# Second one-hots of a spread written by VectorE in pairs of tokens, on one core of a Trainium2 chip

### What does this kernel compute?

```python
q = (xb @ w_query).reshape(tb, PEER_HEADS, 2, PEER_KEY_DIM // 2)
s = jnp.einsum('thpd,hpnd->thpn', q, sub_keys)
top_s, top_i = lax.top_k(s, PEER_TOPK)
...
gate = jax.nn.softmax(best_s, axis=-1)
u = jnp.take(expert_down, eid, axis=0)
act = jax.nn.gelu(jnp.einsum('thkd,td->thk', u, xb))
v = jnp.take(expert_up, eid, axis=0)
return jnp.einsum('thk,thkd->td', gate * act, v)
```

### Which lines change?

In the first spread VectorE writes four of a group's eight second one-hots instead of three, in a layout in pairs of tokens (`paired2`: the two tokens of a pair lie side by side for each key); ScalarE writes the other four as before. In the first pass, which makes the spread of chunk 1, ScalarE still writes all eight in the plain layout. In the second and third pass VectorE writes all eight in pairs, in one operation between its two writes for `hot1`, and ScalarE writes none. TensorE reads the tokens that lie in pairs with a stride of two elements as its stationary operand.

```diff
@@ -53,7 +53,7 @@
 SGROUPS = DT // TG
 RGROUPS = SGROUPS // ROUNDS
 
-ON_DVE = 3
+ON_DVE = 4
 
 TURN = 16
 
@@ -157,6 +157,8 @@
         parts = sb("parts", [P, DT // 2, PARTS, 2], BF16)
         away = sb("away", [P, DT])
         hot2 = sb("hot2", [P, 2, TG, NK], BF16)
+
+        paired2 = hot2.rearrange("p k (t u) n -> p k t (u n)", u=2).rearrange("p k t (n u) -> p k t n u", u=2)
         iotab = sb("iotab", [P, NK], BF16)
         silz = sb("silz", [P, DC, N_ADA - 1 + QUAD])
         fold = sb("fold", [P, N_ADA])
@@ -744,14 +746,15 @@
                                   stop=not start, skip_group_check=True)
                 return z
 
-            def spread_group(grp, k):
+            def spread_group(grp, k, pairs=0):
 
                 pe.wait_ge(hot_ready, grp + 1)
                 pe.wait_ge(hot2_ready, grp + 1)
                 pe.wait_ge(spread_free, grp + 1)
                 for t in range(TG):
                     for c in range(PARTS):
-                        m = pe.matmul(tps[:, k, t * CK:(t + 1) * CK], hot2[:, k, t, :], hot1[:, c, k, t // 2, :, t % 2],
+                        m = pe.matmul(tps[:, k, t * CK:(t + 1) * CK], paired2[:, k, t // 2, :, t % 2] if t < pairs else hot2[:, k, t, :],
+                                      hot1[:, c, k, t // 2, :, t % 2],
                                       start=(c == 0), stop=(c == PARTS - 1))
                 m.then_inc(spread_done, 1)
 
@@ -775,13 +778,13 @@
                             half_landed(n // 2 % 4, n // 8)
                         bank_free(n)
                     expert_tile(n // 4 % 2, n % 4, range(4 * half, 4 * half + 4))
-                    spread_group(g + layer * CHUNKS * SGROUPS, g % 2)
+                    spread_group(g + layer * CHUNKS * SGROUPS, g % 2, ON_DVE)
 
                 def spread_step(it, c, j):
 
                     if c < CHUNKS:
                         n = it * BODY + j
-                        spread_group(n + (layer * CHUNKS + c) * SGROUPS, j % 2)
+                        spread_group(n + (layer * CHUNKS + c) * SGROUPS, j % 2, TG if c > 1 else 0)
 
                 def dots_tile(tile, j):
 
@@ -1143,7 +1146,7 @@
                 for t in of:
                     i = act.activation(hot2[:, k, t, :], iotab[:, :], ACT.Abs, bias=away[:, bass.ds(token + t, 1)])
                 i.then_inc(away_set, 1)
-                act.wait_ge(away_set, n + 1)
+                act.wait_ge(away_set, g + ((layer * 2 + c) * SGROUPS + 1))
                 at = slice(of.start, of.stop)
                 act.activation(hot2[:, k, at, :], hot2[:, k, at, :], ACT.Relu, bias=1.0, scale=-1.0).then_inc(hot2_ready, 1)
 
@@ -1191,7 +1194,7 @@
 
                 for c in range(CHUNKS):
 
-                    if c + 1 < CHUNKS:
+                    if c == 0:
                         hot2_group(layer, c + 1, 0, 0, 0, range(TG))
                     if c:
                         act.wait_ge(coef_t_ready, layer * TILES + c * CK + 2)
@@ -1206,7 +1209,7 @@
                             tile_gelu(layer, tile + c * CK, j, func)
                         if c + 1 < CHUNKS and tile:
                             taken(layer, c, tile - 1)
-                        if c + 1 < CHUNKS and tile + 1 < CK:
+                        if c == 0 and tile + 1 < CK:
                             hot2_group(layer, c + 1, tile + 1, (tile + 1) % 2, (tile + 1) * TG, range(TG))
                         for q in row_dots_at(c, j):
                             row_gelu(layer, it * PASS_UNITS[c] + (FIRST_UNIT[c] + q // 2), q % 2, func)
@@ -1663,7 +1666,7 @@
                 link(v.tensor_copy(parts[:, :, 1, :], in_pairs(rest)))
                 link(v.tensor_tensor(parts[:, :, 2, :], in_pairs(rest), parts[:, :, 1, :], ALU.subtract))
 
-            def hot_group(layer, c, g, k, token, pair, both=False):
+            def hot_group(layer, c, g, k, token, pair, seconds=0):
 
                 first = (layer * CHUNKS + c) * SGROUPS
                 tok, pair = bass.ds(token, TG), bass.ds(pair, TG // 2)
@@ -1671,10 +1674,12 @@
                 v.tensor_tensor(onehot1[:, k, :, :, :], bcast(iota2[:, c * CK:(c + 1) * CK, :], 1, [P, TG // 2, CK, 2]),
                                 bcast(keys[:, 0, tok].rearrange("p (t u) -> p t u", u=2), 2, [P, TG // 2, CK, 2]),
                                 ALU.is_equal).then_inc(hot1_set, 1)
-                if both:
-                    some = [P, ON_DVE, NK]
-                    v.tensor_tensor(hot2[:, k, 0:ON_DVE, :], bcast(iotab[:, :], 1, some),
-                                    bcast(keys[:, 1, bass.ds(token, ON_DVE)], 2, some), ALU.is_equal)
+                if seconds:
+                    some = [P, seconds // 2, NK, 2]
+                    i = v.tensor_tensor(paired2[:, k, 0:seconds // 2, :, :], bcast(iota2[:, :, :], 1, some),
+                                        bcast(keys[:, 1, bass.ds(token, seconds)].rearrange("p (t u) -> p t u", u=2), 2, some), ALU.is_equal)
+                    if seconds == TG:
+                        i.then_inc(hot2_ready, 1)
                 v.wait_ge(hot1_set, g + (first + 1))
                 box = [P, TG // 2, PARTS, CK, 2]
                 v.tensor_tensor(hot1[:, :, k, :, :, :].rearrange("p c t n u -> p t c n u"), bcast(onehot1[:, k, :, :, :], 2, box),
@@ -1707,7 +1712,7 @@
                 gate_parts(job)
                 with v.Fori(0, ROUNDS) as it:
                     for g in range(RGROUPS):
-                        hot_group(layer, 0, it * RGROUPS + g, g % 2, it * (RGROUPS * TG) + g * TG, it * (RGROUPS * TG // 2) + g * TG // 2, True)
+                        hot_group(layer, 0, it * RGROUPS + g, g % 2, it * (RGROUPS * TG) + g * TG, it * (RGROUPS * TG // 2) + g * TG // 2, ON_DVE)
 
                         u, h = it + ROUTED, g // 4
                         if g % 4 == 0:
@@ -1732,7 +1737,8 @@
                         for j in range(TURN):
                             tile = it * TURN + j
                             if c + 1 < CHUNKS:
-                                hot_group(layer, c + 1, tile, j % 2, it * (TURN * TG) + j * TG, it * (TURN * TG // 2) + j * TG // 2)
+                                hot_group(layer, c + 1, tile, j % 2, it * (TURN * TG) + j * TG, it * (TURN * TG // 2) + j * TG // 2,
+                                          TG if c else 0)
                             if c:
                                 tile_coefs(layer, first, c, tile, j)
                             elif not last or j + LEAD < TURN:
```

### Where does the old version spend its time?

The page is one execution under the profiler, slowest core; times in us unless marked ns, Lnnn a source line. Parts: engine busy times, 40 slices in busy tenths (PEclk is TensorE's granted clock), DMA queues, the critical chain, the costliest instruction groups (busy, mean ns, idle before and its releaser), DMA issues.

```text
span 3448.8 us, 48108 instructions
## 1 busy us (share of the span) xinstructions
PE 3270.0 (95%) x16200; PEld 1958.9 (57%) x16200; DVE 2237.7 (65%) x4848; ACT 1210.2 (35%) x3239; POOL 833.4 (24%) x686
## 2 busy tenths in 40 slices
PE   8989998899999999989999899999899999999996
PEld 4445557656666666655445444445755666666664
DVE  1064598998887776772134400169899878777677
ACT  1141105886555550011021100110589545555001
POOL 0000043433333333420000000014343333333332
PEclk9999999999999999989998999999999999999998
DMA  4153227999999999982211122222799999999997
GB/s 153 74 195 148 84 76 269 357 413 395 418 416 411 401 403 420 421 353 82 85 49 55 49 73 73 73 98 81 283 359 410 398 408 411 413 401 402 418 414 315
DMA packets 129964, 927.42 MB, mean 269 GB/s; under 512 B 14848, under 2 KB 15744, under 8 KB 18208
## 3 DMA queue, kind: packets, MB, share of 16 engines
q0 software_dynamic: 73728, 536.90, 38.1%
q1 hardware_dynamic: 52416, 377.51, 27.6%
q10 hardware_dynamic: 3680, 11.36, 0.9%
HBM read 923.59 MB, written 2.12 MB: 268 GB/s over the span
## 4 chain that ended last, share of the span: by engine, by line
PE 55%; DMA 15%; issue 9%; DVE 8%; ACT 1%; DVEq 1%; POOL 1%; POOLq 0%; ACTq 0%
PE proj L545 18%; DMA ring<-in_experts,idx 15%; PE proj L800 14%; PE obk L791 7%; PE proj L537 5%; PE proj L725 4%; PE tps L754 3%; DVE xn L1652 3%; DVE ring L1635 3%; PE proj L861 1%; PE obk L901 1%; POOL ring L453 1%; ACT hT L1153 1%; DVE hT L1680 0%; PE obk L702 0%
## 5 line engine op out<-in xcount | busy, mean ns | idle before, releaser
L453 POOL DMA_INDIRECT ring<-in_experts,idx x512 | 688.7, 1345 | 1243.6 <-DVE xn L1652 1134.3
L800 PE MATMUL proj<-wring,hT 128*128 128x512 f32 x2048 | 952.1, 608 | 19.8 <-DVE hT L1694 17.3
L1635 DVE SCALAR_TENSOR_TENSOR ring<-ring,xn 128x1024 f32<-128x1024 f32 x512 | 609.0, 1221 | 173.9 <-DMA ring<-in_experts,idx 173.3
L791 PE MATMUL obk<-hT,wring 128*128 128x256 f32 x3072 | 694.2, 379 | 0.0
L791 PEld LDWEIGHTS obk<-hT,wring 128*128 128x128 f32 x3072 | 583.5, 190 | 159.5 <-issue 87.5
L1652 DVE SCALAR_TENSOR_TENSOR xn<-ring,coef,xn 128x1024 f32<-128x1024 f32 x512 | 628.7, 1280 | 20.4 <-DVE coef L1642 0.3
L800 PEld LDWEIGHTS proj<-wring,hT 128*128 128x128 f32 x2048 | 378.0, 192 | 405.5 <-issue 377.2
L1144 ACT ACTIVATE hot<-iotab,away 128x128 bf16<-128x128 bf16 x1856 | 567.3, 391 | 0.1
L545 PE MATMUL proj<-hT,wring 128*128 128x512 f32 x1216 | 530.6, 594 | 2.4 <-ACT hT L995 1.4
L545 PEld LDWEIGHTS proj<-hT,wring 128*128 128x128 f32 x1216 | 230.1, 191 | 283.2 <-issue 280.8
L474 POOL TENSOR_TENSOR ring<-ring 128x2048 bf16<-128x2048 bf16 x14 | 56.8, 4059 | 1311.5 <-DVE ring L1595 1311.5
(11 more groups left out here) (267 smaller groups left out, 2142.5 us busy)
## 6 DMA issues: line engine op xcount, KB each, us to landing
wring<-in_slabs SPq DMA_DIRECT2D x356, 1024.0 KB
ring<-in_experts,idx POOLq DMA_INDIRECT x512
x_res<-in_x SPq DMA_DIRECT2D x4, 512.0 KB, 7.8
ring<-in_keys ACTq DMA_DIRECT2D x2, 1024.0 KB, 9.7
out<-x_res SPq DMA_DIRECT2D x4, 512.0 KB, 2.6
ring<-ada_rows ACTq DMA_DIRECT2D x1, 1536.0 KB, 6.5
ring<-in_norm_pre ACTq DMA_DIRECT2D x2, 512.0 KB, 6.3
ring<-ada_rows ACTq DMA_DIRECT2D x1, 1024.0 KB, 19.2
```

The lines of the kernel that those rows point to most:

```text
L453: pool.indirect_dma_start(rows[:, r, :], None, d[f"experts{layer + 1}"], bass.IndirectOffsetOnAxis(idx[:, k, r:r + 1], 0)).then_inc(row[r] ...
L791: m = pe.matmul(obk[:, j % 2, 0:DT], wring[:, k, at + c * P:at + (c + 1) * P], hT[:, c, GB * P:T], start=(c == 0), stop=(c == DC - 1))
L800: m = pe.matmul(proj[:, 2 * b + c, :], coefs[:, b * P:(b + 1) * P], wring[:, k, at + c * 512:at + (c + 1) * 512], start=False, stop=False, ...
L1635: v.scalar_tensor_tensor(rows[:, r, 0:D], rows[:, r, 0:D], 1.0, xn[:, r % GB, :], ALU.mult, ALU.mult, accum_out=dots[:, r:r + 1]).then_inc ...
```

### What were the times without the change?

| | |
|---|---|
| median of 3 runs (lowest to highest) | 3450.12 us (3438.13 to 3452.81) |
| the profiled execution: its own time, and its span | 3450.64 us, 3448.8 us |
| TensorE: busy share of the span, instructions | 95%, 16200 |
| VectorE | 65%, 4848 |
| ScalarE | 35%, 3239 |
| GpSimd | 24%, 686 |
| mean rate of the DMA | 269 GB/s |

### What did the forecast say?

The prediction took VectorE to bound the first spread, with ScalarE just behind, and the transfers to limit the second and third pass. 8 us off and 2 on made about 6 us off: 3444 us, range 3415 to 3520.

### Faster or slower?

About level: a run takes 0.24% less time than it did.

| | before | with the change |
|---|---|---|
| median of 20 runs (lowest to highest) | 3450.3 us (3438.13 to 3458.42) | 3439.65 us (3431.17 to 3447.99) |
| ratio, 95% interval | | 0.9976 (0.9968 to 0.9984) |
| span of the profiled execution | 3448.8 us | 3446.1 us |

The kernel is faster by about 0.24%: by the ratio that is 8.3 us, with an interval from 5.5 to 11.0 us; the medians lie 10.65 us apart. The profiled execution of after is one of the longer ones, so its span says little; its stages say more.

What follows compares the result with a forecast made beforehand.

Steps and rivals of the forecast that it cites:

- The price of the pairwise write: VectorE's second one-hots in pairs: four about 420 ns in the first spread, eight about 690 ns in the later passes.
- VectorE sets the pace in the first spread, with ScalarE just behind: First spread: VectorE busy 96.63 of 100 us bounds it, ahead of PE at 90.45 and ScalarE at 89.00.
- 8 us off in the first spread: First spread: 130 ns less a group on VectorE, over 32 groups and two layers about 8 us off.
- 2 us on in the passes: Second and third pass: VectorE's added work mostly goes into idle time; 2 us net charged over both layers.
- ScalarE's freed time in the passes: Second and third pass: ScalarE loses about 4 us a group of busy time, but was only half busy.
- The sum: Whole kernel: 8 us off and 2 on, about 6 us off, giving 3444 us.
- The way to slower, weights read with a stride of two: PE's reads of second one-hots: 30 ns longer each would add some 115 us, 3565 us; chance of slower 0.35.

### Why was the prediction right, and where its terms were off?

The main cause: in the first spread VectorE works almost without a gap (88.93 of 90 us, before and after) and sets the pace, and its write of second one-hots went from 550 ns (three tokens, plain) to 418 ns (four tokens in pairs). The stage fell from 95.4 to 89.6 us in layer one and to 89.7 in layer two. About 3.6 of these 5.8 us are there with the cheaper write alone; the others came at the ends of the stage and needed ScalarE's dropped activation. With the first spread alone changed the kernel ran at 0.9955 (0.9941 to 0.997) of the time before. Moving the one-hots of the second and third pass to VectorE is the other part, and it costs: alone it ran at 1.0017 (1.0007 to 1.0028). Both together gave 0.9976 (0.9968 to 0.9984).

- **The price of the pairwise write.** Predicted: about 420 ns for four one-hots and 690 ns for eight, by the slope of two rows that were already in pairs (the slope itself gives 683). Measured: 418 and 685 ns. In the plain layout four took 685 ns. So an element more costs 1.05 ns in the plain layout (550 ns for 384, 685 for 512) and 0.52 ns in pairs (418 ns for 512, 685 for 1,024). The Trainium skill, "VectorE: DVE Perf Modes", section "What auto-detection actually checks", says that a two-source operation takes a doubled mode if every tensor is 16-bit with a step of one. In the plain layout the key is repeated along the row, a step of zero; in pairs two neighbours are distinct. The halved cost of an element agrees with that.
- **VectorE sets the pace in the first spread, with ScalarE just behind.** Right. The 100 us from which this was read (VectorE busy 96.63) reach some 40 us into the first pass, but inside the stage it holds as well: of 90 us before the change VectorE was busy 88.93, ScalarE 79.58 and TensorE 77.30. A round of four groups went from 11.89 to 11.36 us, 133 ns a group, which is the whole difference of the two writes. With ScalarE's fifth activation put back the round stayed at 11.35 us; with the four one-hots in the plain layout it rose to 12.42 us.
- **8 us off in the first spread: too little.** The stages gave 11.5 us in all. Eight rounds at 0.53 us are 4.2 us a layer, as predicted. The prediction left out the ends of the stage. The last handover from TensorE through ScalarE to VectorE came 1.0 us sooner: from the start of the last matmuls to ScalarE's move it fell from 1.81 to 0.79 us, and with ScalarE's fifth activation put back it was 2.30 us. The opening round became 1.05 us shorter in layer one, from 11.73 to 10.68 us, twice what the pace gives; with the fifth activation back it was 11.46 us. So ScalarE's lighter load, which the prediction took only as what does not stop the gain, had a part in it: with that activation back, 3.6 of the 5.8 us remained.
- **2 us on in the passes: too little.** Alone they cost about 6 us (0.0017 of 3448.2). The prediction rightly named the place, TensorE's wait for the first one-hots in the second pass, but took most of it to be hidden since the transfers were the limit. Less of it was hidden than that: with the passes changed alone that wait rose from 10.5 to 14.5 us in layer one and from 12.0 to 15.4 us in layer two. In the whole change the transfers were as full as before (DMA share 0.99 from 795 to 1050 us in both kernels), and the second pass still became longer. VectorE's wait for gathered rows fell by only about 6 us there with the passes changed alone (34.2 to 28.2), so it took up only a part of the added writes. In the third pass, where TensorE was busy 239.74 of 240 us before the change, the stage then moved by less than a microsecond.
- **ScalarE's freed time in the passes is worth nothing.** Right. It was busy 50.84 us of 100 in the second pass and is now busy 8.72, and the pass did not get shorter. Per group that is about 3.4 us, where the prediction counted about 4 by adding up mean durations, which overlap.
- **The sum: in part luck.** About 6 us off was forecast. Read from the stages and from the passes alone, the two terms are 11.5 us off and about 6 on, together 5.5 us off: each was about 4 us too small, and the errors cancelled. Measured were 3439.65 us for the forecast 3444, 10.65 us off by the medians and 8.3 us (5.5 to 11.0) by the ratio. What exceeds 5.5 us is placed in no stage; the stages are read from one execution of each kernel.
- **The way to slower, weights read with a stride of two, did not come.** 576 matmuls took 18.3 us against 18.2, and a weight load 97 ns against 96. The Trainium skill, "TensorE: Matmul & The Clock Gate", section "Weight-path perf modes — Fast Weight Load (FWL) and DoubleRow", lists the read pattern of fast weight loads as "packed or strided". The rows fit that: both patterns take the same time within about 1%.

What stays open: why ScalarE started its last move of the first spread 1 to 1.5 us late with five activations a group and not with four. That the added wait in the second pass comes from the place of the new write on VectorE, ahead of the first one-hots, is read from the rows; an order with the first one-hots ahead was not tried.

### What carries over to other kernels?

Find the stage where an engine runs almost without a gap and price the change there: 133 ns a group on VectorE came out of every group of that stage, while about 3.4 us a group taken off a half-idle ScalarE gave nothing. Look at the ends of the stage as well: here they gave about 1.6 of the 5.8 us that the stage gained. An engine that is 80% busy on average may still have no free time at the moments when another waits for it: work added ahead of what it hands over then lengthens that wait. When a change has two parts, time them alone; here one part gave 0.45% and the other took back 0.17%.

### What did the runs show of the hardware?

GpSimd's issue of an indirect transfer became longer, though nothing on GpSimd changed. The group over the whole execution, kernel before, with the first spread changed alone, and with the passes changed alone (columns: busy us, mean ns, idle before):

```profile
L453 POOL DMA_INDIRECT ring<-in_experts,idx x512 | 688.7, 1345 | 1243.6 <-DVE xn L1652 1134.3
```

```profile
L455 POOL DMA_INDIRECT ring<-in_experts,idx x512 | 688.2, 1344 | 1221.0 <-DVE xn L1655 1112.8
```

```profile
L455 POOL DMA_INDIRECT ring<-in_experts,idx x512 | 782.0, 1527 | 1150.8 <-DVE xn L1655 1042.6
```

The longer issue comes with the change of the passes, where VectorE's writes came in and ScalarE's activations went: 1344 ns without it, 1527 ns with it. In the first pass, which stays as it was, the mean is 1198 ns before and 1199 ns with the passes changed (660 to 785 us). The Trainium skill, "GPSIMD Engine Reference", section "Key points", says that GpSimd shares its SBUF interfaces with VectorE and contends with VectorE's instructions that have two SBUF inputs, as these writes have. The rows agree with it, but no run here separates that contention from other causes, nor its part in the 6 us that the passes cost.
